# Starting the second block's input projection with token tile 0 alone

**Profiler page.** The page is one execution under the profiler, slowest core; times in us unless marked ns, Lnnn a source line. Parts: engine busy times, 40 slices in busy tenths (PEclk is TensorE's granted clock), DMA queues, the critical chain, the costliest instruction groups (busy, mean ns, idle before and its releaser), DMA issues.

```text
span 2532.2 us, 40555 instructions
## 1 busy us (share of the span) xinstructions
PE 2514.1 (99%) x15445; PEld 2159.4 (85%) x15445; DVE 1651.8 (65%) x2018; ACT 1334.9 (53%) x1753; POOL 222.1 (9%) x94
## 2 busy tenths in 40 slices
PE   9999999999999999999999999999999999999998
PEld 9999877888888888888888888888888888888887
DVE  6665574777676775445586868785667677775444
ACT  5454563655556554444545455454665656554443
POOL 1000000022131221000000000000012121121000
PEclk9999999999999999999999999999999999999999
DMA  7765335566666656556655555555566666666554
GB/s 232 252 205 155 113 127 182 169 183 182 190 186 187 183 182 215 192 191 193 191 176 167 175 153 171 162 163 178 173 189 187 190 189 188 185 194 212 192 193 156
DMA packets 241432, 462.26 MB, mean 183 GB/s; under 512 B 14360, under 2 KB 23377, under 8 KB 240673
## 3 DMA queue, kind: packets, MB, share of 16 engines
q1 hardware_dynamic: 239633, 453.44, 58.0%
q0 software_dynamic: 1568, 7.10, 0.9%
q10 hardware_dynamic: 112, 0.03, 0.0%
HBM read 458.40 MB, written 2.12 MB: 182 GB/s over the span
## 4 chain that ended last, share of the span: by engine, by line
PE 99%; DVE 0%; ACT 0%; issue 0%; POOL 0%; DVEq 0%; POOLq 0%; ACTq 0%
PE acc L232 13%; PE acc L252 13%; PE tp L252 13%; PE acc L234 13%; PE acc L233 13%; PE tp L254 7%; PE acc L254 7%; PE acc L918 3%; PE acc L920 2%; PE acc L921 2%; PE acc L1145 1%; PE acc L1147 1%; PE acc L1146 1%; PE tp L1627 1%; PE acc L926 1%; PE acc L928 1%
## 5 line engine op out<-in xcount | busy, mean ns | idle before, releaser
L219 DVE TENSOR_TENSOR wlo<-raw,whi 128x1024 fp32r<-128x1024 f32 x856 | 1070.7, 1258 | 748.1 <-ACT whi L214 746.5
L214 ACT ACTIVATE whi<-raw 128x1024 fp32r<-128x1024 f32 x856 | 903.1, 1059 | 1005.1 <-PE acc L234 456.2
L252 PE MATMUL acc<-ahl,whi 128*128 128x512 f32 x1408 | 494.2, 395 | 0.6 <-DVE ahl L337 0.6
L252 PE MATMUL tp<-ahl,whi 128*128 128x512 f32 x1408 | 494.2, 395 | 0.0
L254 PE MATMUL tp<-ahl,wlo 128*128 128x256 f32 x1408 | 394.8, 280 | 0.0
L254 PE MATMUL acc<-ahl,wlo 128*128 128x256 f32 x1408 | 394.6, 280 | 0.0
L252 PEld LDWEIGHTS acc<-ahl,whi 128*128 128x128 f32 x1408 | 264.0, 187 | 62.6 <-issue 1.0
L252 PEld LDWEIGHTS tp<-ahl,whi 128*128 128x128 f32 x1408 | 263.9, 187 | 61.9
L232 PE MATMUL acc<-whi,ahl 128*128 128x512 f32 x752 | 298.8, 397 | 0.3 <-DVE ahl L337 0.3
L234 PE MATMUL acc<-whi,ahl 128*128 128x512 f32 x752 | 293.4, 390 | 0.0
L233 PE MATMUL acc<-wlo,ahl 128*128 128x512 f32 x752 | 292.8, 389 | 0.0
(11 more groups left out here) (271 smaller groups left out, 2968.2 us busy)
## 6 DMA issues: line engine op xcount, KB each, us to landing
raw<-in_w_up_dram SPq DMA_DIRECT2D x176, 512.0 KB, 3.8
raw<-in_ffn_w_in_dram SPq DMA_DIRECT2D x176, 512.0 KB, 4.1
raw<-in_hgrn_w_in_dram SPq DMA_DIRECT2D x160, 512.0 KB, 3.7
raw<-in_w_in_dram SPq DMA_DIRECT2D x88, 512.0 KB, 3.8
raw<-in_w_down_dram SPq DMA_DIRECT2D x88, 512.0 KB, 3.7
raw<-in_ffn_w_out_dram SPq DMA_DIRECT2D x88, 512.0 KB, 3.7
raw<-in_w_out_dram SPq DMA_DIRECT2D x32, 512.0 KB, 3.6
raw<-in_hgrn_w_out_dram SPq DMA_DIRECT2D x32, 512.0 KB, 3.9
```

Source lines behind the costliest of these rows:

```text
L214: act.activation(whi[:, s, :], raw[:, s, :], ACT.Copy).then_inc(hi_done, 1)
L219: dve.tensor_tensor(wlo[:, s, :], raw[:, s, :], whi[:, s, :].bitcast(F32), ALU.subtract).then_inc(lo_done, 1)
L252: pe.matmul(o[:, ct % 2, :].rearrange("p (a t) -> p a t", a=2), whi[:, s, c], ahl[:, :, kt, :], start=(kt == 0), stop=False, skip_group_ch ...
```

**Starting point.**

| what | before |
|---|---|
| median of the timed runs | 2525.87 us |
| the profiled execution | 2534.18 us, span 2532.2 us |
| PE busy | 2514.1 us, 99% of the span |
| VectorE (DVE) busy | 1651.8 us, 65% |
| ScalarE (ACT) busy | 1334.9 us, 53% |
| chain that ended last | PE 99% |
| last product of the down projection starts | 1191.78 us |
| first product of in2 starts | 1196.68 us |
| PE busy from 1192.01 to 1196.68 us | 4.36 of 4.67 us, granted clock 1.00 |

**Reference program.**

```python
# end of the first block
y = (gelu(gate) * up) @ w_down            # F = 5632 -> 2048
x = x + rms_norm(y, post_ffn_norm)
# start of the second block
h = rmsnorm(x, norm_pre_mix)
u = h @ w_in                              # 2048 -> 5 * 2048 columns: q | f_fwd | f_bwd | i | g
q, f_f, f_b, v, g = split(u)
...                                       # bidirectional gated recurrence, output projection, conv FFN
```

**Patch.**

`last_products` turns quarter 0 of tile 0 (four 128 x 128 transposes) between its last two chunks, in tile 1's pass. The first two chunks of in2 are multiplied with tile 0 (`ahead_products(..., 0)`), then quarter 0 of tile 1 is turned, and the two chunks are multiplied with tile 1, with quarter 1 of both tiles turned between them. The dummy transposes of this stage and the turn of quarter 1 by token are gone. The operands of quarter 0 are split by tile, in 128-column pieces. VectorE's order at the boundary changes (`ahead_last_dve` for `last_dve`): `last_y`, which multiplies the last 512 columns with the gain out of PSUM, and the additions of quarter 2 come at its end, behind the low parts of quarters 0 and 1. ScalarE's square of the last group goes to `ybuf` and no longer to the other PSUM bank, at all four ends of a back projection. `gbd` moves by 3 x 2048 columns in SBUF.

```diff
@@ -176,6 +176,7 @@
             ahl = sb("ahl", [P, 2, KT, S], F32R, r)
             ahi, alo = ahl[:, 0, :, :], ahl[:, 1, :, :]
         with ExitStack() as r:
+            sb("hold7", [P, 3 * D], where=r)
             gbd = sb("gbd", [P, D], where=r)
 
 
@@ -390,6 +391,55 @@
                 for c in range(2 * nch):
                     s_load(sp, ph, i, 2 * nch, c, w_tile(w, CK * (c % nch), i * (2 * GC) + c // nch * GC))
 
+        def ahead_turn(pe, t):
+
+            x_ready("down1")(pe, 0, t)
+            for k in range(4):
+                mm = pe.transpose(tp[0][:, k, t * P:(t + 1) * P], x[:, t, k * P:(k + 1) * P], ident[:, :])
+            mm.then_inc(sem("pre_turned") if t else sem("ahead_turned"), 1)
+
+        def ahead_act(act, t):
+
+            if t:
+                act.wait_ge(sem("pre_turned"), 4 * WHOLE.index("in2") + 1)
+            else:
+                act.wait_ge(sem("ahead_turned"), 1)
+            for kt in range(4):
+                act.activation(ahi[:, kt, t * P:(t + 1) * P], tp[0][:, kt, t * P:(t + 1) * P], ACT.Copy,
+                               scale=gains[:, 2, kt:kt + 1]).then_inc(sem("pre_hi") if t else sem("ahead_hi"), 1)
+
+        def ahead_dve(dve, t, kts):
+
+            for kt in kts:
+                if t:
+                    dve.wait_ge(sem("pre_hi"), lo_ready("in2", kt | 1))
+                else:
+                    dve.wait_ge(sem("ahead_hi"), (kt | 1) + 1)
+                c = slice(t * P, (t + 1) * P)
+                dve.scalar_tensor_tensor(out=alo[:, kt, c], in0=tp[0][:, kt, c], scalar=gains[:, 2, kt:kt + 1],
+                                         in1=ahi[:, kt, c].bitcast(F32), op0=ALU.mult, op1=ALU.subtract)\
+                   .then_inc(sem("pre_lo") if t else sem("ahead_lo"), 1)
+
+        def ahead_products(pe, n, out, t):
+
+            for j in range(2):
+                pe.wait_ge(lo_done, n + j + 1)
+                s = (n + j) % RING
+                for k in range(CK):
+                    kt, c = CK * j + k, slice(k * GC, (k + 1) * GC)
+                    if t:
+                        pe.wait_ge(sem("pre_lo"), lo_ready("in2", kt))
+                    else:
+                        pe.wait_ge(sem("ahead_lo"), kt + 1)
+                    xh, xl = ahi[:, kt, t * P:(t + 1) * P], alo[:, kt, t * P:(t + 1) * P]
+                    pe.matmul(out[:, t, :], xh, whi[:, s, c], start=(kt == 0), stop=False)
+                    pe.matmul(out[:, t, :], xh, wlo[:, s, c], start=False, stop=False)
+                    mm = pe.matmul(out[:, t, :], xl, whi[:, s, c], start=False, stop=False)
+                if t:
+                    mm.then_inc(chunk_used, 1)
+                    if j == 0:
+                        pre_pe(pe, "in2", 1, x, x_ready("down1"))
+
         def last_products(pe, ph, k, n, xhi, xlo, kts):
 
             out = acc[(gb[ph] + NG - 1) % 2]
@@ -406,17 +456,19 @@
                         mm = pe.matmul(out[:, t, :], xl, whi[:, s, c], start=False, stop=(j == RING - 1 and kk == CK - 1))
                     if t:
                         mm.then_inc(chunk_used, 1)
+                    if t and j == RING - 2 and ph == "down1":
+                        ahead_turn(pe, 0)
                 if t == 0:
                     mm.then_inc(sem("token0"), 1)
 
         def last_act(act, ph, k, t, end):
 
-            a, other = acc[(gb[ph] + NG - 1) % 2], acc[(gb[ph] + NG) % 2]
+            a = acc[(gb[ph] + NG - 1) % 2]
             if t == 0:
                 act.wait_ge(sem("token0"), k + 1)
             else:
                 act.wait_ge(chunk_used, end)
-            act.activation(other[:, t, :], a[:, t, :], ACT.Square, accum_out=psq[:, k, t, NG - 1:NG])\
+            act.activation(ybuf[:, t, (NG - 1) * GC:NG * GC], a[:, t, :], ACT.Square, accum_out=psq[:, k, t, NG - 1:NG])\
                .then_inc(sem("last_sq"), 1)
             act.wait_ge(sem("last_sq"), NT * k + t + 1)
             act.wait_ge(sem("rest"), 2 * k + 2)
@@ -457,6 +509,28 @@
             add(0, 1)
             last_y(dve, ph, k, 1, gain_row)
             add(1, 1)
+
+        def ahead_last_dve(dve, ph, k, gain_row, nxt):
+
+            add = add_rows(dve, ph, k)
+            unroot_dve(dve, ph, k, 0)
+            add(0, 0)
+            s_lo(dve, nxt, 0, 0, 0)
+            ahead_dve(dve, 0, (0, 1))
+            s_lo(dve, nxt, 0, 0, 1)
+            ahead_dve(dve, 0, (2, 3))
+            unroot_dve(dve, ph, k, 1)
+            add(0, 1)
+            add(1, 0)
+            ahead_dve(dve, 1, (0, 1))
+            add(1, 1)
+            ahead_dve(dve, 1, (2, 3))
+            s_lo(dve, nxt, 0, 0, 2)
+            pre_dve(dve, nxt, 1, 2)
+            for t in range(NT):
+                last_y(dve, ph, k, t, gain_row)
+            for t in range(NT):
+                add(2, t)
 
         def back_pe(pe, ph, k, nch, ready):
             pe.wait_ge(ready, FG)
@@ -502,9 +576,13 @@
                     back_group_act(act, ph, k, i, 1)
             last_act(act, ph, k, 0, cb[ph] + 4 * nch)
             if nxt:
-                for c in range(LEAD):
+                for c in range(2):
                     s_hi(act, nxt, 0, 0, c)
+                ahead_act(act, 0)
             last_act(act, ph, k, 1, cb[ph] + 4 * nch)
+            if nxt:
+                s_hi(act, nxt, 0, 0, 2)
+                ahead_act(act, 1)
 
         def back_dve(dve, ph, k, nch, gain_row, nxt):
             for i in range(2):
@@ -517,7 +595,7 @@
                 if not i:
                     back_group_dve(dve, ph, i, 1, nch, gain_row)
             if nxt:
-                last_dve(dve, ph, k, gain_row, nxt)
+                ahead_last_dve(dve, ph, k, gain_row, nxt)
             else:
                 for t in range(NT):
                     unroot_dve(dve, ph, k, t)
@@ -542,7 +620,7 @@
         def x_ready(ph):
 
             def wait(e, q, t=None):
-                e.wait_ge(sem(f"{ph}_x"), 2 * q + 2 if t is None else 2 * t + q + 1)
+                e.wait_ge(sem(f"{ph}_x"), 2 * q + 2 if t is None else 2 * q + t + 1 if ph == "down1" else 2 * t + q + 1)
             return wait
 
 
@@ -1671,9 +1749,14 @@
             for n in range(N2):
                 if n % CPG == 0:
                     group(pe, gb[H2] + n // CPG)
-                if n < CPG:
+                if n == 0:
+                    ahead_products(pe, cb[H2], m2_acc(0), 0)
+                    ahead_turn(pe, 1)
+                    ahead_products(pe, cb[H2], m2_acc(0), 1)
+                if 0 < n < CPG:
                     lead_pe(pe, H2, n, x, x_ready("down1"))
-                products(pe, cb[H2] + n, n % RING, m2_acc(n), ahi, alo, CK * (n % CPG), KT, "in2" if n < CPG else None)
+                if n > 1:
+                    products(pe, cb[H2] + n, n % RING, m2_acc(n), ahi, alo, CK * (n % CPG), KT, "in2" if n < CPG else None)
                 between(n)
 
             for n in range(len(LAID2) - RING):
@@ -1821,7 +1904,9 @@
                     root(1)
 
             for n in range(LEAD, N2):
-                if n < CPG:
+                if n == LEAD:
+                    pre_act(act, H2, 1, 2)
+                elif n < CPG:
                     lead_act(act, H2, n, 2)
                 s_hi(act, H2, 0, 0, n)
                 if n == 7:
@@ -1978,7 +2063,7 @@
                     normed(3)
 
             for n in range(LEAD, N2):
-                if n < CPG:
+                if LEAD < n < CPG:
                     lead_dve(dve, H2, n, 2, add_rows(dve, "down1", 1))
                 s_lo(dve, H2, 0, 0, n)
                 if n == 7:
```

**Estimate beforehand.** The prediction took TensorE to bound the kernel. It put 1.6 us won in the first two chunks ahead of late additions that delay quarter 2's turn by 2.2 us: 2525.9 + 2.2 = 2528.1 us, range 2524.8 to 2531.5.

**Effect.** The kernel needs nearly the same time, 0.29% more.

The kernel after takes 2539.7 us, the median of 20 runs (2529.93 to 2548.18), the kernel before 2526.09 us in the same session (20 runs, 2524.14 to 2536.51). The ratio after to before is 1.0029, 95% interval 1.0016 to 1.0042: slower by 0.16% to 0.42%. The ratio is a better number than the 13.6 us between the two medians, because the times of both kernels lie on two levels 9 to 10 us apart: before 14 runs at 2524 to 2527 us and 6 at 2534.7 to 2536.5 us, after 7 at 2530 to 2532 us and 13 from 2537.7 us up. A median falls on one level or on the other, and here the two medians fell on different ones. The medians of the lower levels are 2525.87 and 2530.39 us, 4.5 us or 0.18% apart; the ratio takes in the runs of both levels, and so part of the difference between them.

The account below looks back on a forecast made before the run.

Parts of the forecast that it names:

- TensorE bounds the kernel: Whole kernel: TensorE is busy 99% of the span, so only its waits and fillers at the one boundary count.
- the new wait: Ahead of quarter 2's turn before chunk 2: TensorE idles from about 1200.6 to 1204.4 us, awaiting VectorE's two additions.
- the square into SBUF and the moved gain row: ScalarE's square into SBUF and the gain row's new place: worth nothing visible.
- The sign: Whole kernel: a slight loss of 2.2 us, within 0.5%.
- side case: Behind the idle time at the boundary: if the clock fell in the 3.8 us of idling, some 2 us more lost.
- the gain ahead of the wait: First two chunks of in2: they end near 1200.6 us, where before they ended at 1202.21 us, 1.6 us won.
- 2.3 were estimated: VectorE at the boundary: three waits for ScalarE's high parts, some 2.3 us together, against 0.36 us before.
- 2.2 were forecast: Turn of quarter 2, ahead of chunk 2: begins 2.2 us later than before, with no slack behind to catch up.
- The price of the other side: Boundary: VectorE's waits much shorter, additions by 1201 us, up to 2.2 us won, 2523.7 us; faster by over 0.5%: 0.01.
- 2525.9 + 2.2 us: Whole kernel: the time before plus the later turn of quarter 2 gives 2528.1 us.

Follow-up runs that it names:

- the second set: The kernel after, unchanged, timed again beside the kernel before: median 2531.63 us (12 runs) against 2526.78 us, ratio 1.0023 (1.0008 to 1.0037).

**Why the prediction was wrong.**

**The main cause.** The kernel is slower because VectorE makes the additions of quarter 2 last. TensorE, which needs them for the turn ahead of chunk 2, stood idle for 3.77 us, and behind that its granted clock fell to 0.50 for some 3.5 us. With the additions put back ahead of quarter 1's low parts and nothing else touched, the stretch from the first tail product of the down projection to the turn of quarter 3 fell from 31.88 to 26.81 us (before: 27.44 us), and the ratio to before from 1.0029 to 1.0001 (0.9982 to 1.0019). That boundary is 4.4 to 4.5 us of the outcome. The other 9.1 us of the 13.6 us between the medians come from a second level of the kernel's time, on which the kernel before runs too, and not from the boundary: on it the 512-column matmuls of one of the two up projections take 399 ns in place of 391.

**What held.** That TensorE bounds the kernel, and that the new wait is the one for the additions of quarter 2. Its length, 3.8 us forecast and 3.77 us measured, was hit by luck in part: the end of chunk 1 and the turn were forecast 19.5 and 23.3 us behind the first tail product and came at 20.1 and 23.87 us, so both ends were some 0.6 us late. That the square into SBUF and the moved gain row are worth nothing: alone they measured 27.47 us for the stretch and a ratio of 0.9989 (0.9971 to 1.0007). The sign was right too.

**The first step that failed: the sum leaves the clock at full speed.** The prediction forecast 3.8 us of idle TensorE and treated a fall of the clock as a side case worth "some 2 us". It came in both traces of this kernel and cost 1.58 us: with 30 dummy transposes in the idle time, and the turn as late as ever, the stretch took 30.30 us in place of 31.88 and the clock stayed at 1.00. A hint was at hand, since the kernel before fills its own waits at this very place with dummies and shows 1.00 there.

**A mis-sized term: the gain ahead of the wait.** 1.6 us were forecast as won by the end of chunk 1, and 0.99 us were (1.15 us, counted to where the next operation could have started). VectorE waited 0.68, 1.12 and 0.98 us for ScalarE's high parts, 2.8 us together where 2.3 were estimated. The second of these waits lies ahead of tile 1's products, and all three ahead of the additions, so the turn of quarter 2 came 2.8 us late (23.87 against 21.09 us behind the first tail product) where 2.2 were forecast. 2.8 + 1.6 = 4.4 us, against the 2.2 us of the prediction. The price of the other side, up to 2.2 us won if the additions came early, does not follow from the prediction's own sum either, which wins 1.6 us by the end of chunk 1; with the additions early 0.63 us were won.

**The step that put the median out of the range: one time for two levels.** 2525.9 + 2.2 us was formed as if the kernel had one time. One of the three times of before was 2534.93 us and its profiled execution took 2534.18 us, 9 us above the others, and that was passed over as scatter. It is a level: in one of the two up projections, ahead of the changed boundary or behind it, the 512-column matmuls take 399 ns and not 391, at a granted clock of 1.00. Counted in windows, that is 1360 matmuls in 240 us in place of 1387, 2%; over a stage of some 450 us that is an estimated 9 us, as far as the levels lie apart. The changed kernel fell on that level in 13 of 20 runs and then in 5 of 12, the kernel before in 6 of 20, 10 of 29 and 5 of 17. On the lower level the changed kernel takes 2530.4 us, 4.5 us more than before and inside the forecast range of 2524.8 to 2531.5 us; it is the level that put the median, 2539.7 us, outside it.

**What stays open.** Whether the change makes the upper level more frequent. 18 of 32 against 21 of 66 leans that way; the second set alone, 5 of 12 against 5 of 17, does not, and two kernels with nearly all of the change had 5 of 12 each. What sets the level was not tried. Three runs lie higher still, two of the kernel before at 2545.6 and 2546.0 us and one of the changed kernel at 2548.18 us. Both up projections at 399 ns would fit them, but no trace of such a run exists.

**What to carry to other kernels.**

An engine that starts early on part of its input needs the rest as early. Write down in what order the producer must deliver for every consumer's next step; here the work moved to the end of VectorE's list was what TensorE asked for next, and one swap of order was worth 5 us. When a sum gives TensorE an idle time of several microseconds, put the clock's fall into the sum and not beside it. And when a few runs show two values 9 us apart, forecast and compare level by level, or by a stretch of the trace that both kernels share.

**What the runs showed of the hardware that was not expected.**

- The same matmul has two durations at full clock: 391 or 399 ns for a 512-column product of an up projection, through the whole stage, from one run to the next, with unchanged code.
- How soon the clock falls differs from run to run. In one trace the 8 transposes behind 3.77 us of idling took 1.09 us and the clock fell right behind them, 1.3 us after the idle time had ended; in another, behind 3.75 us, it stood at 0.50 already and they took 1.97 us. The price of the stretch was the same within 0.04 us.
- The clock can fall with no idle time in the records. In the first mixer, near 240 us, where 32 matmuls of 15 columns (L1084, 4.45 us) stand between the projections, it was 0.50 in the trace of the kernel after and 1.00 in that of before:

```profile
237.00:242.00 5.00, 5.00 (x40) 0.82 0.63 159
242.00:247.00 5.00, 5.00 (x25) 0.50 0.23 91
```

```profile
237.00:242.00 5.00, 5.00 (x47) 1.00 0.60 156
242.00:247.00 5.00, 5.00 (x43) 1.00 0.19 72
```

This code is the same in all kernels. Of the six traces four have the fall: both of the kernel after, that of the kernel with only the side parts of the change, and, shorter, that with the idle time filled. The traces of before and of the kernel with the additions put back do not have it. The changed stretch begins 3.3 us later after (1184.44 us) than before (1181.12 us), and that is no part of the change's price. Both traces start the first projection at 11.01 us, and nearly all of the distance arises at this fall: the 15-column matmuls start at 237.59 against 237.33 us, and where the tail of the first output projection begins, the traces stand at 441.0 and 437.7 us.
